# Twenty float32 products of a constant at the start of TensorE's program

**Trace summary.** One profiled execution on the slowest core, in us unless ns is written; L12 is line 12 of the kernel. 1 busy time (PEld: TensorE's weight loads), 2 busy tenths in 40 slices (PEclk: granted clock), 3 DMA queues, 4 the chain that ended last, 5 costly groups with the idle time before them and its releaser, 6 DMA issues.

```text
span 432.2 us, 7387 instructions; the slowest of 8 cores (429.1 to 432.2 us)
## 1 busy us (share of the span) xinstructions
PE 408.4 (94%) x2854; PEld 368.3 (85%) x2854; DVE 297.6 (69%) x435; ACT 253.8 (59%) x426; POOL 174.7 (40%) x154
## 2 busy tenths in 40 slices
PE   1998999999999999989999999999999999999993
PEld 1477999887777767856999999999999999999992
DVE  4578799886868778669999755555655555555532
ACT  2576767746878887799657544444444444444450
POOL 0068876593869496576533221112111211121101
PEclk9999999999999999999999999999999999999995
DMA  7998989649100000002544766555555556551003
GB/s 185 285 312 264 323 293 274 216 93 318 55 2 0 0 2 0 2 1 63 183 151 140 229 206 190 176 182 189 196 180 179 181 194 191 179 173 44 2 1 97
DMA packets 21074, 64.27 MB, mean 149 GB/s; under 512 B 3088, under 2 KB 3984, under 8 KB 20144
## 3 DMA queue, kind: packets, MB, share of 16 engines
q1 hardware_dynamic: 20176, 63.41, 46.8%
q10 hardware_dynamic: 864, 0.40, 0.5%
HBM read 62.75 MB, written 1.05 MB: 148 GB/s over the span
## 4 chain that ended last, share of the span: by engine, by line
PE 76%; DVE 9%; POOL 5%; ACT 4%; issue 4%; DMA 2%; SPq 0%; DVEq 0%; ACTq 0%; POOLq 0%
PE ps L70 18%; PE ps L71 18%; PE ps L72 18%; PE ps L684 3%; PE ps L793 3%; PE ps L794 3%; PE ps L763 2%; PE ps L809 2%; PE ps L811 2%; PE ps L810 2%; DMA q_raw<-in_w_kv 2%; POOL x_lo L491 1%; DVE mx L1391 1%; DVE p_lo L352 1%; ACT rounded L65 1%
## 5 line engine op out<-in xcount | busy, mean ns | idle before, releaser
L647 POOL TENSOR_TENSOR silu<-silu,rs 128x256 f32<-128x256 f32 x22 | 31.0, 1409 | 149.4 <-ACT silu L1227 149.4
L352 POOL TENSOR_TENSOR p_lo<-probs,p_hi 128x512 fp32r<-128x512 f32 x32 | 43.4, 1363 | 30.7 <-ACT p_hi L65 30.2
L65 ACT ACTIVATE rounded<-ws_raw 128x1024 fp32r<-128x1024 f32 (+1 forms) x35 | 35.8, 1032 | 30.5 <-PE ps L72 27.7
L1058 ACT ACTIVATE probs<-ps 128x512 f32<-128x512 f32 (+1 forms) x68 | 40.9, 601 | 18.2 <-PE ps L794 17.3
L65 ACT ACTIVATE p_hi<-probs 128x512 fp32r<-128x512 f32 (+1 forms) x68 | 42.4, 630 | 0.0
L352 DVE TENSOR_TENSOR p_lo<-probs,p_hi 128x512 fp32r<-128x512 f32 x32 | 26.2, 820 | 16.5 <-ACT p_hi L65 16.4
L65 ACT ACTIVATE k_st<-ws_raw 128x1024 fp32r<-128x1024 f32 x19 | 20.1, 1060 | 24.2 <-PE ps L72 24.2
L1445 DVE TENSOR_TENSOR v_hi<-ws_raw,v_hi 128x1024 fp32r<-128x1024 f32 x18 | 25.0, 1387 | 12.1 <-ACT v_hi L65 12.1
L1445 DVE TENSOR_TENSOR k_st<-ws_raw,k_st 128x1024 fp32r<-128x1024 f32 x19 | 23.3, 1224 | 13.3 <-ACT k_st L65 13.3
L65 ACT ACTIVATE v_lo<-ws_raw 128x1024 fp32r<-128x1024 f32 x18 | 19.1, 1060 | 22.4 <-PE ps L72 22.4
L1445 DVE TENSOR_TENSOR rounded<-ws_raw,rounded 128x1024 fp32r<-128x1024 f32 x18 | 23.1, 1286 | 13.0 <-ACT rounded L65 13.0
(11 more groups left out here) (292 smaller groups left out, 1499.9 us busy)
## 6 DMA issues: line engine op xcount, KB each, us to landing
ws_raw<-in_w_stream SPq DMA_DIRECT2D x74, 512.0 KB, 3.8
ws_raw<-in_x_rest SPq DMA_DIRECT2D x7, 1024.0 KB, 9.5
x_tok<-in_x_tok SPq DMA_DIRECT2D x14, 512.0 KB, 8.6
qu_raw<-in_w_qu SPq DMA_DIRECT2D x12, 256.0 KB, 9.2
x_own<-in_x_own SPq DMA_DIRECT2D x4, 288.0 KB, 11.4
q_raw<-in_w_kv SPq DMA_DIRECT2D x2, 512.0 KB, 9.4
ws_raw<-in_w_qu SPq DMA_DIRECT2D x4, 256.0 KB, 13.6
ws_raw<-in_x_tok SPq DMA_DIRECT2D x2, 512.0 KB, 9.3
```

Of the source, the lines that this page charges most:

```text
L65: return act.activation(hi, src, ACT.Copy, scale=scale)
L352: subtract(dst[keys_of, n % RING, :], probs[keys_of, n % P_RING, :], p_hi[keys_of, n % RING, :].bitcast(F32), ALU.subtract).then_inc(pool_ ...
L1058: act.activation(probs[0:r, n % P_RING, :], ps[0:r, 4 + (g + kt) % 2, :], ACT.Exp, scale=SCALE).then_inc(exp_done, 1)
```

**Old kernel.**

| what | before |
|---|---|
| time, median of 3 runs | 434.72 us |
| time of the profiled execution, and its span on the slowest core | 434.31 us, 432.2 us |
| spans of the 8 cores | 429.1 to 432.2 us |
| TensorE busy | 408.4 us (94%) |
| TensorE's share of the chain that ended last | 76% |
| mean granted TensorE clock, core 7 | 0.989 |
| own keys and values (line 684), 48 instructions, core 7 | 9.41 to 24.00 us |
| duration of one of them: median, longest | 379 ns, 796 ns |
| start of line 684 on cores 0, 2, 4, 6 | 10.16, 9.56, 10.55, 9.75 us |

**Task.**

```python
h = rmsnorm(h_res, norm_mix[l])
proj = h @ w_in[l]
q = proj[..., :D_ATTN].reshape(B, L, N_HEADS, HEAD_DIM)
k = proj[..., D_ATTN:D_ATTN + D_KV].reshape(B, L, N_KV_HEADS, HEAD_DIM)
v = proj[..., D_ATTN + D_KV:D_ATTN + 2 * D_KV].reshape(B, L, N_KV_HEADS, HEAD_DIM)
u = proj[..., D_ATTN + 2 * D_KV:]
q = apply_axial_rope(rmsnorm(q, q_norm[l]), cos, sin)
k = apply_axial_rope(rmsnorm(k, k_norm[l]), cos, sin)
attn = rmsnorm(gqa_bidirectional(q, k, v), attn_out_norm[l])
pool = rmsnorm(multiscale_pool(u, w_pool[l]), pool_scale[l])
```

**Patch.** TensorE, once the constants are set, issues twenty float32 products of ones (128x128) by ones into bank 6, and only then the own keys and values. Nothing reads their result: the products of the norms start their sums anew.

```diff
-    TURN_RING = 3
+    TURN_RING, WARM = 3, 20
...
             pe.wait_ge(m.consts_set, 2)
+            for n in range(WARM):
+                pe.matmul(ps[:, NORMS, 0:P], ones[:], ones[:, 0:P], start=True, stop=True)
             for k in range(KT):
                 own_keys_values(k)
```

**After the run.** Run time stayed within half a per cent, up by 0.2%.

The change made the kernel slower: 435.64 us against 434.69 us (medians of 20 executions each), a ratio of 1.002 with a 95% interval of 1.0011 to 1.003. Ratios and mean spans leave out the executions in which a part of the cores ran at a visibly lower granted clock (one of the twenty after the change, 475.26 us); the medians are over all executions. In the profiled execution the cores' spans go from 429.1 to 432.2 us before to 428.4 to 433.6 us after; their mean rises by 0.86 us, from 431.09 to 431.95 us.

The account below looks back on a forecast made before the run. It took TensorE's slow start, then the chain through ScalarE's split and GpSimd's x_lo to TensorE's later products, as the bound; 434.7 us less 0.8 us, GpSimd's idle time, gave 433.9 us, range 432.9 to 434.9.

Parts of the forecast that it names:

- The own products begin at 1.2 GHz, and 1.4 us are to be had.: TensorE's first own products: about eight slow instructions at 0.17 us extra, some 3.6 us at 1.2 GHz after idling.
- The added products take 8.3 us and end near 9.4 us.: TensorE's start: 13 instructions at some 0.28 us, then 27 at 0.17 us, from 1.1 us.
- The third of the four parts in which x_own arrives caps the gain.: Own products of k = 4 need this part, at ScalarE at 16.79 us: about 0.5 us open, elsewhere up to 1.4.
- The gain goes through GpSimd's x_lo: Chain from ScalarE's next split through x_lo at 27.36 us to products at 40.63 us; gain capped at 0.8 us.
- the 0.8 us: GpSimd's idle time before x_lo, taken as the cap on the gain and subtracted from 434.7 us.
- the predicted path: Chain from the own products through ScalarE's next split and GpSimd's x_lo to the products at 40.63 us.
- The queries follow without a wait.: Query products on TensorE: the prediction named no wait there and counted none in its sum.
- The strongest way to slower: Added products stay slow (40 at 0.3 us, to 13 us), delay the own ones by 3.6 us: near 436.5 us.
- The slower side: The whole kernel coming out slower by over 0.2%: chance 0.08, beside 0.44 for faster and 0.48 for within 0.2%.

Follow-up runs that it names:

- the run with the filled wait: The change plus eight more products of ones between the fourth and fifth query blocks, against the kernel before: 435.36 us, ratio 0.9992 (0.9979 to 1.0006).

**Why the prediction was wrong.**

The prediction was 433.9 us, 0.8 us faster than before, with a range to 434.9 us; the kernel took 435.64 us, 0.95 us slower.

The main cause: TensorE, fast from the start, reached the fifth of eight query weight blocks about 1.6 us sooner on core 1, and that block's low half (the rest that is left when a float32 operand is rounded to fp32r, which VectorE computes) was not there. On core 1 TensorE waited 2.88 us where it had not waited before, and then issued 24 instructions in 7.25 us instead of 5.6 us, as its granted clock fell to 0.50 among them; six of the eight cores waited 2.2 to 3.3 us, and on four of these the clock fell. When VectorE made that half and the next one earlier in its program, no core waited there, and the kernel with the twenty products took 434.58 us against 435.62 us before (ratio 0.9978, 0.9959 to 0.9997), and 433.85 against 434.60 us on another chip (0.9986, 0.9969 to 1.0003); without that order it had 1.002 (1.0011 to 1.003) and, timed again, 1.0025 (1.001 to 1.0041). That order alone, without the products, gave 435.45 against 435.62 us. So, as an estimate, the fast start is worth 0.9 to 1.2 us by the medians (434.58 against 435.45 us, and 433.85 against 435.01 us with four products) and 0.6 to 1.0 us by the mean span of the cores. The wait and the clock behind it cost some 1.8 us, the 0.4% between the two ratios with and without the early order.

Step by step:

- *The own products begin at 1.2 GHz, and 1.4 us are to be had.* Right in kind, too small: they went from a mean of 14.84 us to 12.84 us on the four cores where the clock held and no data were late, 2.0 us.
- *The added products take 8.3 us and end near 9.4 us.* They took 6.3 us on core 1 and ended at 7.3 to 8.7 us. The gap that this left was harmless up to 1.8 us and let the clock fall where it was 2.3 us, so two of eight cores won next to nothing in their own products (14.39 us on core 0). That is a part of the shortfall, not of the loss.
- *The third of the four parts in which x_own arrives caps the gain.* It did so on three cores in the trace (waits of 0.6 to 2.1 us), on the others it was there in time. On core 6 the clock fell to 0.50 behind such a wait of 1.96 us.
- *The gain goes through GpSimd's x_lo (the low half of an x tile, which it may start 0.8 us sooner, the time it idled before it) and is handed on to the end.* This is the step that failed: on six of eight cores nothing was handed on, and 2.2 to 3.3 us of waiting stood in the place of the 0.8 us. The prediction took the earlier start of GpSimd's x_lo as a gain and did not ask which engine it runs beside. (The 0.8 us were also read on one core; on the others GpSimd had idled 1.6 to 3.4 us.) With GpSimd's tile moved ahead, VectorE's own x tile took 2.47 to 2.89 us instead of 1.20 us on six cores, and the fifth query block's low half, which comes behind it, was ready 2.3 us later on core 1. When GpSimd was held back until VectorE was done, VectorE's tile took 1.20 us on all cores and TensorE waited at most 1.4 us at that block; the kernel still took 436.39 us against 435.62 us before, as TensorE then waited 1.6 to 1.9 us for GpSimd at the norms of the own tokens, the products in which the predicted path ended.
- *The queries follow without a wait.* Never said, but in the sum. Before, the fifth block's low half was ready at about 28.2 us and TensorE came at 29.07 us on core 1: 0.9 us of room, less than the 1.6 us by which it came sooner. On the eight cores the room was 0.1 to 2.6 us, so on some of them a wait was due even without the collision; with GpSimd held back, five of eight cores waited 0.4 to 1.4 us.
- *The strongest way to slower: the added products run on to 13 us and delay the own ones.* They never did. (The sum given for it does not come out either: 434.7 plus 3.6 less 1.4 is 436.9, not 436.5 us.) The slower side had 0.08, too little, as the room of the next consumers behind the sped-up stage had not been read.

The change alone was not timed on the chips of the runs with the early order, so that comparison goes by ratios to the kernel before on each chip. What stays open is whether a tenth of a per cent of the loss comes from the added products as such: four of them, too few to keep the clock, were timed 0.4% slower once and 0.1% slower, with an interval that holds no change, the second time.

**What to carry to other kernels.**

Before a stage is sped up, read for each operand of the next stage how long it lay ready before TensorE took it: where that room is smaller than the gain, the gain ends as a wait, and a wait of 2 to 3 us can cost the clock as well (here 2.9 us of waiting and 1.7 us of slow products on one core; behind nine of twelve such waits the clock fell). A fast start pays only with the supply moved too: the twenty products cost 0.95 us alone, and with two of VectorE's query splits moved forward they brought 0.9 to 1.2 us. Ask of every engine that is set free earlier which other engine it will then overlap.

**What the runs showed of the hardware.**

- A VectorE and a GpSimd subtraction of two SBUF tiles did not run side by side. On core 1 of the changed kernel VectorE's began 1.4 us before GpSimd's ended and itself ended 1.08 us after it; the same 1.08 us stood on core 2 (29.61 us against 28.53 us). Turned round, in the kernel before, VectorE took its 1.20 us, and GpSimd's tile 4.89 us instead of 2.39 us on core 1.
- A recorded start 0.37 us ahead of VectorE's was not enough for GpSimd to be the first (kernel before, core 7: GpSimd at 27.36 us took 5.67 us, VectorE at 27.73 us took 1.20 us); 0.45 us was, in the run with the filled wait (GpSimd at 27.70 us took 2.40 us, VectorE at 28.15 us took 3.05 us).
- The granted clock of the windows does not show the slow pace at which a kernel starts: 1.00 stood beside own products that took up to 797 ns each, and 0.50 beside the same pace once the clock had been up and had fallen (up to 792 ns on core 0 of the changed kernel).
- The clock outlived gaps of 0.6 to 1.8 us before the own products on five cores of the changed kernel and fell behind gaps of 2.3 us on two. No sharp edge showed: with GpSimd's tile held back it outlived gaps of 2.36, 2.55 and 2.62 us on three cores and fell behind 2.65 us on one. Behind the later wait at the fifth block it fell on nine of twelve cores in two traces of the change; on three, behind 2.25, 2.35 and 2.60 us, it held.
